# Dilated attention in an encoder layer: accumulators evicted bank by bank, and the queries of dilation 16 copied to contiguous rows

**Trace summary.** The page is one execution under the profiler, slowest core; times in us unless marked ns, Lnnn a source line. Parts: engine busy times, 40 slices in busy tenths (PEclk is TensorE's granted clock), DMA queues, the critical chain, the costliest instruction groups (busy, mean ns, idle before and its releaser), DMA issues.

```text
span 2563.9 us, 38673 instructions; the slowest of 8 cores (2521.9 to 2563.9 us)
## 1 busy us (share of the span) xinstructions
PE 2155.0 (84%) x12010; PEld 1074.7 (42%) x12190; DVE 1188.0 (46%) x1990; ACT 1093.5 (43%) x1403; POOL 939.2 (37%) x1279
## 2 busy tenths in 40 slices
PE   0588898999936768788838599999999999999996
PEld 0344444444412334444526234444444444444443
DVE  6433236677734646656547342433343434334221
ACT  2466663333303456656645343424243333334311
POOL 2366931111415478887635311212121121212101
PEclk9999998999977858767769799999999999999998
DMA  8688899999997666787475855453626272715150
GB/s 234 220 272 281 274 281 136 141 147 148 142 127 219 213 176 160 156 188 146 78 202 169 171 145 124 156 140 133 164 99 194 80 201 74 207 58 173 58 164 33
DMA packets 235397, 415.82 MB, mean 162 GB/s; under 512 B 94848, under 2 KB 138912, under 8 KB 225216
## 3 DMA queue, kind: packets, MB, share of 16 engines
q1 hardware_dynamic: 164544, 312.08, 43.5%
q0 software_dynamic: 65312, 84.24, 19.8%
q10 hardware_dynamic: 5344, 17.01, 2.2%
HBM read 352.77 MB, written 90.08 MB: 173 GB/s over the span
## 4 chain that ended last, share of the span: by engine, by line
PE 69%; DMA 12%; DVE 6%; issue 5%; ACT 4%; SPq 3%; POOL 0%; ACTq 0%; DVEq 0%; POOLq 0%
PE ps_h L1763 24%; PE ps_h L1786 12%; PE pj_ps L734 10%; PE ps_acc L1071 5%; DMA Us<-uo 5%; PE ps_fr L1743 4%; PE ps_s L1054 4%; PE pj_ps L731 3%; DMA g_s<-ysb 2%; DMA v_s<-vo 2%; PE gr_ps L692 2%; ACT pT L1092 1%; PE ps_fr L1731 1%; PE ps_fr L1722 1%; DVE acc L1132 1%
## 5 line engine op out<-in xcount | busy, mean ns | idle before, releaser
L1763 PE MATMUL ps_h<-h2T,w 128*128 128x512 bf16 x2212 | 500.9, 381 | 7.4 <-ACT h2T L1864 4.7
L1688 POOL TENSOR_TENSOR sacc<-sacc,sqr 128x512 f32<-128x512 f32 x160 | 202.7, 1267 | 794.8 <-ACT sqr L1805 785.9
L1763 PEld LDWEIGHTS ps_h<-h2T,w 128*128 128x128 bf16 x2256 | 221.1, 98 | 282.4 <-issue 22.2
L1980 DVE TENSOR_TENSOR actT<-ps_h,silu 128x512 bf16<-128x512 f32 x176 | 121.7, 691 | 403.2 <-PE ps_h L1763 261.7
L1786 PE MATMUL ps_h<-actT,w_b 128*128 128x512 bf16 x1379 | 303.7, 379 | 1.5
L1883 ACT ACTIVATE silu<-ps_h 128x512 f32<-128x512 f32 x176 | 104.8, 595 | 375.3 <-PE ps_h L1763 350.3
L1092 ACT ACTIVATE pT<-ps_s 128x1024 bf16<-128x1024 f32 x192 | 196.7, 1026 | 141.4 <-PE ps_s L1054 139.6
L734 PE MATMUL pj_ps<-xn,win_b 128*128 128x512 bf16 x1055 | 246.0, 381 | 5.8 <-issue 4.2
L1071 PE MATMUL ps_acc<-pT,vd 128*65 128x128 bf16 (+1 forms) x1280 | 186.9, 315 | 75.6 <-DVE acc L1132 38.8
L1117 DVE TENSOR_TENSOR pT<-pT,maskT 128x1024 bf16<-128x1024 bf16 x192 | 139.7, 729 | 149.9 <-ACT pT L1092 132.7
L1786 PEld LDWEIGHTS ps_h<-actT,w_b 128*128 128x128 bf16 x1408 | 137.7, 98 | 166.2
(11 more groups left out here) (228 smaller groups left out, 3319.8 us busy)
## 6 DMA issues: line engine op xcount, KB each, us to landing
xt<-xothT SPq DMA_DIRECT2D x24, 2048.0 KB, 13.1
w<-w1b SPq DMA_DIRECT2D x141, 256.0 KB, 3.1
w<-w3b SPq DMA_DIRECT2D x141, 256.0 KB, 3.8
xt<-xaT SPq DMA_DIRECT2D x12, 2048.0 KB, 15.6
Uc<-Us SPq DMA_DIRECT2D x64, 256.0 KB, 6.3
wat<-waT ACTq DMA_DIRECT2D x32, 512.0 KB, 4.6
xq<-xres POOLq DMA_DIRECT2D x8, 2048.0 KB, 9.2
y_out<-xq POOLq DMA_DIRECT2D x32, 512.0 KB, 6.1
```

The lines of the kernel that those rows point to most:

```text
L1688: e.tensor_tensor(out=sacc[i % 2][:], in0=sacc[i % 2][:], in1=sqr[g % 2][:], op=ALU.add).then_inc(s_add, 1)
L1763: i = e.matmul(out=h_bank(tt, 2 * j + wi)[:], lhsT=w13[k % NW][:, wi, kc, :], rhs=h2T[:, kc, :], start=(kc == 0), stop=(kc == 7))
L1980: e.tensor_tensor(out=actT[:, j, :], in0=h_bank(tt, 2 * j + 1)[:], in1=silu[k % 2][:], op=ALU.mult).then_inc(s_act, 1)
```

**Timings so far.**

| | us |
|---|---|
| time, median of 3 runs | 2552.26 (2536.36 to 2556.31) |
| the profiled execution's own time | 2565.41 |
| its span on the slowest core (core 2) | 2563.9 |
| spans of the other cores | 2521.9 to 2561.4 |
| first scores to last score matmul of stage b | 895.0 to 1282.3 |

**Reference program.**

```python
SEQ, DEC_SEQ, D_MODEL, N_HEADS, HEAD_DIM = 16384, 4096, 1024, 8, 64
DILATION_BRANCHES = ((128, 1), (512, 4), (2048, 16))
Q_BLOCK = 128

def _dilated_attention(q, k, v):
    """q, k, v: (B, S, H, HEAD_DIM). Centred dilated windows, keys gathered by stride."""
    b, s_len, h, dh = q.shape
    n_blk = s_len // Q_BLOCK
    scale = HEAD_DIM ** -0.5
    branches = []
    for window, dil in DILATION_BRANCHES:
        half = (window // (2 * dil)) * dil
        pads = ((0, 0), (half, half), (0, 0), (0, 0))
        branches.append((jnp.pad(k, pads), jnp.pad(v, pads), half, dil))

    def block(i):
        start = i * Q_BLOCK
        qb = lax.dynamic_slice_in_dim(q, start, Q_BLOCK, axis=1)
        qpos = start + jnp.arange(Q_BLOCK)
        outs, lses = [], []
        for kp, vp, half, dil in branches:
            offs = jnp.arange(-half, half + 1, dil)
            pos = qpos[:, None] + offs[None, :]
            valid = (pos >= 0) & (pos < s_len)
            kg = jnp.take(kp, pos + half, axis=1)
            vg = jnp.take(vp, pos + half, axis=1)
            sc = jnp.einsum('bqhd,bqnhd->bhqn', qb, kg,
                            preferred_element_type=jnp.float32) * scale
            sc = jnp.where(valid[None, None], sc, -jnp.inf)
            m = jnp.max(sc, axis=-1, keepdims=True)
            p = jnp.exp(sc - m)
            den = jnp.sum(p, axis=-1, keepdims=True)
            o = jnp.einsum('bhqn,bqnhd->bqhd', p / den, vg.astype(jnp.float32))
            outs.append(o)
            lses.append(jnp.transpose((m + jnp.log(den))[..., 0], (0, 2, 1)))
        wts = jax.nn.softmax(jnp.stack(lses, axis=0), axis=0)
        out = jnp.sum(wts[..., None] * jnp.stack(outs, axis=0), axis=0)
        return out.astype(q.dtype)

    out = lax.map(block, jnp.arange(n_blk))
    return jnp.moveaxis(out, 0, 1).reshape(b, s_len, h * dh)

def _encode(...):
    h = _rmsnorm(x, norm1_g[l]) * (1.0 + sc1) + sh1
    q, k, v, u = jnp.split(h @ w_in[l], [ATTN_WIDTH, 2 * ATTN_WIDTH, 3 * ATTN_WIDTH], axis=-1)
    ...
    attn = _dilated_attention(q, k, v)
    ssm = _s5_bidirectional(u, ...)
    mixed = jnp.concatenate([_rmsnorm(attn, attn_norm_g[l]), _rmsnorm(ssm, ssm_norm_g[l])], axis=-1) @ w_o[l]
    x = x + g1 * mixed
    h = _rmsnorm(x, norm2_g[l]) * (1.0 + sc2) + sh2
    x = x + g2 * ((jax.nn.silu(h @ w1[l]) * (h @ w3[l])) @ w2[l])
    return _rmsnorm(x, final_g)
```

**Change tried.** The eviction of a unit's accumulator is split by bank. In d16 the first bank goes after the unit's second group and the second bank after its fourth, still head 0 by VectorE and head 1 by ScalarE. In d14 VectorE adds both heads from PSUM into `acc16` in place, the first bank after the last group and the second bank one step later; ScalarE has no part in it, `accsb` is gone, and the stores read `acc16`. TensorE waits for each bank separately, at groups 0 and 2. The d16 evictions of the next pair wait for all stores of the last. The queries of dilation 16 are copied by VectorE to `q16`, one row after another for each residue, 16 copies in all (four ahead of the first group, then one in each d14 unit for the next pair), and the d16 scores read them there; the keys are read as before, at a stride of 16 elements.

```diff
--- before.py
+++ after.py
@@ -927,8 +927,8 @@
         s_pvB = sem("s_pvB")
         s_evA = sem("s_evA")
         s_evB = sem("s_evB")
-        s_addB = sem("s_addB")
-        s_ao = [sem(f"s_ao{i}") for i in range(2)]
+        s_ao = sem("s_ao")
+        s_q16 = sem("s_q16")
         psc = ExitStack()
         Gx = sb("Gx", [128, 129, 2, 32], F32, psc)
         Sall = sb("Sall", [128, 3, 2, 32], F32, psc)
@@ -955,7 +955,7 @@
             srow = sb("srow", [128, 1024], F32, pb)
             wat = [sb(f"wat{i}", [128, 1024], F32, pb) for i in range(2)]
             acc16 = sb("acc16", [65, 2, SEG], F32, pb)
-            accsb = [sb(f"accsb{i}", [65, 2, 1024], F32, pb) for i in range(2)]
+            q16 = sb("q16", [128, 16, SEG // 16], BF16, pb)
             acc_ps = ps("ps_acc", [128, 2, 1024], F32, pb)
             s_ps = [ps(f"ps_s{i}", [128, 2, 512], F32, pb) for i in range(2)]
 
@@ -995,7 +995,6 @@
                 v_s, v0 + (HALO - 256) * 130, [[4 * 130, 128], [512 * 130, 9], [1, 520]])).then_inc(s_va[i], 16)
 
         def sp_b(e):
-            n_ao = [0, 0]
             for p in range(4):
                 if p == 3:
                     e.wait_ge(s_pvB, NG * 3)
@@ -1018,20 +1017,18 @@
                 for u in range(4):
                     un = 4 * p + u
                     c0 = u * 1024
-                    e.wait_ge(s_evA, 8 * p + 4 + u + 1)
-                    e.wait_ge(s_addB, un + 1)
+                    e.wait_ge(s_evA, 2 * (8 * p + 4 + u + 1))
+                    e.wait_ge(s_evB, 2 * (8 * p + 4 + u + 1))
                     for h in range(2):
-                        e.dma_start(out=attn_s.ap()[2 * p + h, :, c0:c0 + 1024], in_=accsb[un % 2][0:64, h, :]).then_inc(s_ao[un % 2], 16)
+                        e.dma_start(out=attn_s.ap()[2 * p + h, :, c0:c0 + 1024], in_=acc16[0:64, h, c0:c0 + 1024]).then_inc(s_ao, 16)
                         e.dma_start(out=den_s.ap()[2 * p + h:2 * p + h + 1, c0:c0 + 1024],
-                                    in_=accsb[un % 2][64:65, h, :]).then_inc(s_ao[un % 2], 16)
-                        n_ao[un % 2] += 32
+                                    in_=acc16[64:65, h, c0:c0 + 1024]).then_inc(s_ao, 16)
                 if p + 2 < 4:
                     i = p % 2
                     e.wait_ge(s_pvB, NG * (p + 1))
                     sp_b_kq(e, p + 2)
                     sp_b_v(e, p + 2)
-            for i in range(2):
-                e.wait_ge(s_ao[i], n_ao[i])
+            e.wait_ge(s_ao, 1024)
 
         def pool_b(e):
             e.dma_start(out=maskT[:], in_=consts.ap()[:, 640:1152]).then_inc(s_mask, 16)
@@ -1048,11 +1045,16 @@
                     if n >= 2:
                         e.wait_ge(s_ex, n - 1)
                     qbase = r + 128 * d * b0
+                    if kind == "d16" and gi == 0:
+                        e.wait_ge(s_q16, 4 * p + u + 1)
                     for ci, (c0, w, qb) in enumerate(((0, 128, 0), (128, 256, 0), (384, 128, 1))):
                         kbase = r + HALO - 64 * d + 128 * d * (b0 + ci)
                         for h in range(2):
-                            i = e.matmul(out=s_ps[n % 2][:, h, c0:c0 + w], lhsT=kT[p % 2][64 * h:64 * h + 64, sl(kbase, 128, d)],
-                                         rhs=qT[p % 2][64 * h:64 * h + 64, sl(qbase + 128 * d * qb, w, d)],
+                            hs = slice(64 * h, 64 * h + 64)
+                            k_ = kT[p % 2][hs, sl(kbase, 128, d)]
+                            q_ = q16[hs, r, 128 * qb:128 * qb + w] if d == 16 else qT[p % 2][hs, sl(qbase + 128 * d * qb, w, d)]
+                            i = e.matmul(out=s_ps[n % 2][:, h, c0:c0 + w], lhsT=k_,
+                                         rhs=q_,
                                          start=True, stop=True, skip_group_check=True)
                     i.then_inc(s_sc, 1)
                 if n >= LOOK:
@@ -1065,8 +1067,8 @@
                         started = set()
                     e.wait_ge(s_pm, m + 1)
                     for h in range(2):
-                        if gi == 0 and un > 0:
-                            e.wait_ge(s_evA if h == 0 else s_evB, un)
+                        if gi in (0, 2) and un > 0:
+                            e.wait_ge(s_evA if h == 0 else s_evB, 2 * un - 1 + gi // 2)
                         for chunk, cols_, o_ap, bank in pv_pieces(kind, d, r, b0, h):
                             i = e.matmul(out=o_ap, lhsT=varr[d][p % 2][:, chunk, r, 65 * h:65 * h + 65], rhs=pT[m % 3][:, h, cols_],
                                          start=(h, bank) not in started, stop=False, skip_group_check=True)
@@ -1077,6 +1079,12 @@
             if n >= 2:
                 e.wait_ge(s_mw, n - 1)
             e.dma_start(out=wat[n % 2][:], in_=waT.ap()[n]).then_inc(s_wal[n % 2], 16)
+
+        def q16_copy(e, p, u):
+            rs = slice(4 * u, 4 * u + 4)
+            if u == 0:
+                e.wait_ge(s_kq[p % 2], 32 * (p // 2 + 1))
+            e.tensor_copy(out=q16[:, rs, :], in_=qT[p % 2][:].rearrange("p (a r) -> p r a", r=16)[:, rs, :]).then_inc(s_q16, 1)
 
         def act_b(e):
             seq = [(p, g) for p in range(4) for g in GROUPS]
@@ -1095,27 +1103,39 @@
                 if n >= LOOK:
                     m = n - LOOK
                     p, (kind, u, gi, ng, d, r, b0) = seq[m]
-                    if gi == ng - 1:
+                    if kind == "d16" and gi % 2 == 1:
                         e.wait_ge(s_pvB, m + 1)
-                        if kind == "d16":
-                            if p and u == 0:
-                                e.wait_ge(s_addB, 4 * p)
-                            e.activation(out=acc16[:, 1, :].rearrange("p (q r) -> p r q", r=16)[:, 4 * u:4 * u + 4, :],
-                                         in_=acc_ps[0:65, 1, :].rearrange("p (r q) -> p r q", q=256), func=AF.Copy).then_inc(s_evB, 1)
-                        else:
-                            un = 4 * p + u
-                            if un >= 2:
-                                e.wait_ge(s_ao[un % 2], 64 * (un // 2))
-                            e.activation(out=accsb[un % 2][:, 1, :], in_=acc_ps[0:65, 1, :], func=AF.Copy).then_inc(s_evB, 1)
+                        if p and u == 0 and gi == 1:
+                            e.wait_ge(s_ao, 256 * p)
+                        ev16(e, e.activation, 1, u, gi // 2, func=AF.Copy).then_inc(s_evB, 1)
+
+        def ev16(e, op, h, u, bank, **kw):
+            r0 = 4 * u + 2 * bank
+            return op(out=acc16[:, h, :].rearrange("p (q r) -> p r q", r=16)[:, r0:r0 + 2, :],
+                      in_=acc_ps[0:65, h, bank * 512:(bank + 1) * 512].rearrange("p (r q) -> p r q", q=256), **kw)
+
+        def dve_b_ev14(e, p, u, bank):
+            c0 = u * 1024 + bank * 512
+            if u == 0 and bank == 0:
+                e.wait_ge(s_evA, 2 * (8 * p + 4))
+                e.wait_ge(s_evB, 2 * (8 * p + 4))
+            for h in range(2):
+                e.tensor_tensor(out=acc16[:, h, c0:c0 + 512], in0=acc_ps[0:65, h, bank * 512:(bank + 1) * 512],
+                                in1=acc16[:, h, c0:c0 + 512], op=ALU.add).then_inc(s_evA if h == 0 else s_evB, 1)
 
         def dve_b(e):
             seq = [(p, g) for p in range(4) for g in GROUPS]
+            for u in range(4):
+                q16_copy(e, 0, u)
             e.wait_ge(s_mask, 16)
             for n in range(len(seq) + LOOK):
                 if n < len(seq):
                     e.wait_ge(s_ex, n + 1)
                     e.tensor_tensor(out=pT[n % 3][:], in0=pT[n % 3][:], in1=maskT[:].unsqueeze(1).to_broadcast([128, 2, 512]),
                                     op=ALU.mult).then_inc(s_pm, 1)
+                    p, (kind, u, gi, ng, d, r, b0) = seq[n]
+                    if kind == "d14" and gi == 5 and p < 3:
+                        q16_copy(e, p + 1, u)
                     if n % 5 == 2 and n // 5 < 32:
                         k = n // 5
                         if k == 0:
@@ -1123,26 +1143,20 @@
                         e.wait_ge(s_wal[k % 2], 16 * (k // 2 + 1))
                         e.scalar_tensor_tensor(out=wat[k % 2][:], in0=wat[k % 2][:], scalar=1.0, in1=srow[:], op0=ALU.mult,
                                                op1=ALU.mult, accum_out=macc[:, k:k + 1]).then_inc(s_mw, 1)
+                if n > LOOK and seq[n - LOOK - 1][1][0] == "d14" and seq[n - LOOK - 1][1][2] == 7:
+                    dve_b_ev14(e, seq[n - LOOK - 1][0], seq[n - LOOK - 1][1][1], 1)
                 if n >= LOOK:
                     m = n - LOOK
                     p, (kind, u, gi, ng, d, r, b0) = seq[m]
-                    if gi == ng - 1:
+                    if kind == "d16" and gi % 2 == 1:
                         e.wait_ge(s_pvA, m + 1)
-                        if kind == "d16":
-                            e.tensor_copy(out=acc16[:, 0, :].rearrange("p (q r) -> p r q", r=16)[:, 4 * u:4 * u + 4, :],
```

(20 more changed lines are left out.)

**Estimate beforehand.** TensorE paces attention (net 48 us gain), but GpSimd's scan bounds the stage: 21 us of slack plus 7 us from an earlier scan end makes 28 us off 2552.3, so 2524 us, range 2500 to 2548.

**After the run.** About level: a run takes 0.46% less time than it did.

| | before | after |
|---|---|---|
| time, median, us | 2556.31 | 2550.88 |
| ratio of the two, 95% interval | | 0.9954 (0.9931 to 0.9976) |
| span of the profiled execution, slowest core | 2563.9 | 2538.3 (core 6) |

The ratio is about 12 us of 2556: the kernel is faster by half a per cent. (A few executions of either kernel ran disturbed and pull the medians; the ratio is without them.)

The account below looks back on a forecast made before the run.

Parts of the forecast that it names:

- attention would gain far more than the kernel: Attention stage: TensorE side gains net 48 us, but the kernel keeps only 28 us because GpSimd's scan bounds the stage.
- 48 us net on the TensorE side: Attention on TensorE: savings of 30, 16 and 22 us, less store waits and some 10 us of full DVE.
- The wait for the eviction of the dilation 16 units: TensorE's 38.8 us in 16 waits for DVE's d16 eviction: evicting bank by bank removes some 30 us.
- The wait for the add of the other units: TensorE's 31.9 us in 15 waits for the d14 add: about half goes, 16 us.
- The scores of dilation 16: d16 score matmuls: contiguous queries save 0.35 us, half the stride's cost, in each of 64 groups, 22 us.
- The wait for stores: Attention: three waits for the last stores of a head pair, about 3 us each, as a cost.
- short of time in places: d14 units: DVE becomes full with masks, half adds, a copy and weights, costing some 10 us.
- the scan decides: Attention stage: it ends no earlier than GpSimd's scan, and that second bound decides the size of the gain.
- The slack itself: Slowest core: last scan step ends 21 us ahead of the stage's end, so attention gives back only 21 us.
- the scan would end 6 to 8 us earlier: GpSimd's scan: ends 0 to 19 us earlier, likely 6 to 8, adding 7 us to the gain.
- an add from SBUF taken away: GpSimd's scan: losing the add (1.21 us, 16 times) that slowed scan steps is worth up to 19 us.
- 16 copies of queries that hold GpSimd: GpSimd's scan: the 16 query copies may hold GpSimd for about 13 of the add's 19 us.

**Why the prediction was wrong: the second bound moved the other way.**

**Main cause of the measured outcome.** The stage that holds attention also holds GpSimd's scan, and its barrier takes the later of the two. The change made attention 57 us shorter (385.7 to 328.3 us from first to last scores, mean of the cores). But the scan, which had ended 27.5 us ahead of the barrier, became the one that ends it, and it ended later than before: 380.5 us after GpSimd's first instruction of the stage and not 368.9, which is 11.6 us. With 2.4 us of barrier the stage gained 27.5 - 11.6 - 2.4 = 13.5 us, and the kernel 0.46%, about 12. With the last 39 of the scan's 127 steps left out the changed kernel took 0.981 of the time before, and the kernel before, with the same steps left out, 1.002: attention's gain is there, behind the scan.

**Right: attention would gain far more than the kernel.** The prediction had 48 us net on the TensorE side (its terms add up to 49), of which the kernel would keep 28; the traces have 57, and 49 reached the end of the kernel when the scan was short (1 - 0.9809 of 2553). The nearly right sum is in part luck, as it came from terms that missed. The wait for the eviction of the dilation 16 units was to lose some 30 us of 38.8 and is gone from the list. The wait for the add of the other units was to lose half and kept 30.1 of 31.9 us; that both heads are now added by VectorE, one after the other, is a likely reason that no run tested. The scores of dilation 16 were to lose 0.35 us a group and lost 0.62 in the mean of all groups: 0.69 at the upper clock, 0.49 at the lower. (The 0.44 us that it read in dilation 1 lies between the 0.39 and the 0.61 us of the two clock levels.) Left out was the clock, which made the value matmuls beside them shorter too; an estimate from 0.43 us a group, 64 groups and the share of them at the upper clock (16% before, 64% after) is 13 us. The wait for stores was put at 9 us and took 13.0 of VectorE's time in 3 waits. VectorE did become short of time in places: TensorE waited 24.8 us for masks beside 4.7 before, and 30.8 for exponentials beside 9.8, for which there was no term.

**Right: the scan decides.** That attention could give only as much as the scan's slack was foreseen and is shown by the two kernels with a short scan. The slack itself, 21 us on the core that was read, is 15 to 44 us over the eight cores, 27.5 in the mean. A bound should be read on every core.

**Wrong: the step that failed is that the scan would end 6 to 8 us earlier.** It ended 11.6 us later. Those 18 us, less the 6 us by which the mean slack was larger than 21, make most of the distance between the 28 us forecast and the 12 measured. The prediction weighed an add from SBUF taken away (up to 19 us, 16 adds of 1.21 us) against 16 copies of queries that hold GpSimd (13 us). The term for the copies was sound; the 19 us for the add did not come, and one term was missing:

- **The add that was taken away gave almost nothing.** With the evictions changed alone, and no copies, the scan ended 0.9 us earlier than before (4 us, when GpSimd's wait for its own casts of weights, 12.1 us there and 8.9 before, is left out). A step's instructions last 0.32 us undisturbed; in the mean of eight cores their surplus over that was 103 us before, 99 with the evictions alone, 117 with the queries alone and 108 with both. So the add's removal was worth 4 us of surplus and not 19. Two things in the traces bear on it. That surplus is 0.56 to 0.60 us for each us that VectorE spends in masks, reductions, SBUF adds and copies of queries during the scan, so the 16.7 us of adds would be worth some 9 us (an estimate). And before, 12 of the 192 masks ran after the scan's end; with attention faster all ran before it, another 9 us of VectorE or 5 of surplus.
- **The copies cost what was forecast.** With all 16 made by ScalarE the scan ended 8.8 us earlier than in the changed kernel, with attention nearly as fast; 12 us, when the wait for casts (8.9 us there, 5.3 in the changed kernel) is left out. A third of the stage's gain came from the four copies at the start, beside which GpSimd computes what the scan begins with.
- **The faster attention itself crowds the scan; it had no term.** The evictions' 0.9 us and the copies' 8.8 leave 3.7 of the 11.6 us (7 without the waits for casts). What GpSimd does before the scan's first write took 34.2 us and not 24.8, and 14 masks fell beside it and not 6; with the copies on ScalarE 9 did and it took 28.4. That these masks are the remainder is read from the traces alone; no run moved them.

The instructions that replaced the add do not hold GpSimd. On core 6 of the changed kernel:

```profile
1032.14 1.28 DVE L1123 TENSOR_TENSOR acc<-ps_acc,acc 65x512 f32<-65x512 f32 x2
1033.34 0.68 DVE L1134 TENSOR_TENSOR pT<-pT,maskT 128x1024 bf16<-128x1024 bf16 x1
1033.93 1.21 DVE L1144 SCALAR_TENSOR_TENSOR wat<-wat,srow 128x1024 f32<-128x1024 f32 x1
```

```profile
1032.54 0.32 POOL L1360 TENSOR_TENSOR hP<-hP,hQ 128x64 f32<-128x64 f32 x1
1033.00 2.32 POOL L1362 TENSOR_TENSOR Gx<-hP,Gx 128x64 f32<-128x64 f32 x1
```

Beside the two in-place adds from PSUM an instruction of the scan kept its 0.32 us; the next one had not ended when a mask began, and lasted until the reduction behind the mask was over. It is so throughout: of GpSimd's instructions ahead of and in the scan, in the eight kernels, those that ran beside nothing of VectorE but an in-place add (1693) had a median surplus of 0.00 us, beside a mask 0.27, beside a reduction 0.80, beside an add from SBUF 0.80 (only 12 of these), beside a copy of queries 0.85 (56).

The evictions alone took 0.9886 of the time before, better than both parts together at 0.9954, and the queries alone 0.9975 (0.9936 to 1.0013). Added to the evictions, the contiguous queries shortened attention by another 24 us (352.6 to 328.3) and put the end of the scan back by 13 (367.9 to 380.5): a loss as soon as the scan is the bound.

The Trainium skill's page "GPSIMD Engine Reference", section "Specifications", says that GpSimd's SBUF interfaces are shared with VectorE and contend with VectorE instructions that have two SBUF inputs or run in a two-port mode. For the add from two SBUF tensors the trace agrees: while it ran for 1.21 us before, an instruction of the scan of 0.32 us lasted 1.99. It agrees for the masks, too, which have two SBUF inputs, and for the in-place adds, which have one beside one from PSUM and added nothing. The copies have one input, and took 1.03 us for 1024 elements a partition; a 0.17 us memset beside them took 1.03 and a 0.22 us product 1.82. Which mode a strided copy ran in no run here shows.

**What stays open.** No run took away or moved the masks or the `wat` reductions, so their share of the scan's surplus is read from overlaps only. GpSimd also waited for its own casts, in one or two waits of together 0 to 17 us that differ from core to core and from kernel to kernel (in the mean 8.9 us before, 5.3 after, 12.1 with the evictions alone, 8.2 with the queries alone), so lengths of the scan are good to a few us only. From the stage's end to the end of the kernel it took 1269 us after, but 1274 with the evictions alone and 1278 with all copies on ScalarE; the cause is open. The ratios of the two kernels with copies on ScalarE, 0.9930 and 0.9933, are too wide to rank them against the evictions alone.

**What to carry to other kernels.**

When work is taken off the critical engine, look at what else runs to the same barrier, on every core, and write down its slack before counting the gain. Then ask what the change does to that second path too: an engine that seems to have time, as VectorE here at 46% busy, can hold another, as it held GpSimd, so work moved onto it is paid by its neighbour, and work that it does sooner may be, too. If two parts of a change both shorten a path that is no longer the bound, keep the part that costs the bounding path nothing.

**What was not expected of the hardware.**

- In the scores of dilation 16 the stationary operand's stride of 32 bytes costs next to nothing in time. With the granted clock at 1.00 a group took 0.45 us with strided keys and contiguous queries and 0.39 in dilation 1, with both contiguous; at 0.50 it took 0.65 and 0.61. With both strided it took 1.14 at either level, so its price did not depend on the clock. The key loads did get longer, a median of 147 ns against 108 for the other dilations, but they lie beside the matmuls. The Trainium skill's page "SBUF — State Buffer", section "Door 1: The DMA port swizzle", puts SBUF lines at 16 bytes and strides within one as free. The 32 byte stride of the queries fits that; the 8 byte stride of dilation 4 was not free here: 0.63 us at either level, against 0.39 at the upper and 0.61 at the lower.
- With the stride gone from the queries the granted clock rose, and the value matmuls of many groups of dilation 16 fell from 1.06 to 0.63 us, though nothing in them was changed. The rows give a d16 stretch each, in us: the busy time of PE, PEld, DVE, ACT and POOL, the granted clock, the DMA share and GB/s. First the kernel before, then the evictions alone, the queries alone, and both:

```profile
1096.00:1140.00 44.00, 34.97 (x219) 18.13 (x217) 25.11 (x29) 24.57 (x23) 36.57 (x75) 0.57 0.92 229
```

```profile
1059.00:1095.00 36.00, 28.96 (x174) 14.68 (x173) 20.24 (x30) 19.64 (x20) 20.61 (x47) 0.59 0.86 230
```

```profile
1157.00:1193.00 36.00, 23.93 (x215) 15.99 (x213) 26.27 (x32) 23.42 (x22) 30.86 (x53) 0.75 0.89 198
```

```profile
1145.00:1175.00 30.00, 20.54 (x218) 13.19 (x219) 24.82 (x35) 23.59 (x27) 25.29 (x47) 0.83 1.01 204
```

  With strided queries the clock stayed near its lower level of 1.2 GHz, 0.57 and 0.59, even where the evictions no longer stopped TensorE; with contiguous ones it was 0.75 and 0.83. Over all 512 groups of dilation 16 of the eight cores, the scores ran wholly at the upper level in 16% before, 19% with the evictions alone, 43% with the queries alone and 64% with both.
- ScalarE took 2.07 us for the same strided copy for which VectorE took 1.03:

```profile
L1087 ACT ACTIVATE q<-qT x16: 2019/2074/2102, 886.2 to 1141.5; 128x1024 bf16<-128x1024 bf16 x16
```
